# br_pool in plain float32, an output tail by quarters, and down weights on a queue of GpSimd's own

**Trace summary.** The page is one execution under the profiler, slowest core; times in us unless marked ns, Lnnn a source line. Parts: engine busy times, 40 slices in busy tenths (PEclk is TensorE's granted clock), DMA queues, the critical chain, the costliest instruction groups (busy, mean ns, idle before and its releaser), DMA issues.

```text
span 1168.3 us, 17336 instructions
## 1 busy us (share of the span) xinstructions
PE 1029.2 (88%) x6369; PEld 383.8 (33%) x6370; DVE 406.5 (35%) x676; ACT 194.9 (17%) x311; POOL 10.1 (1%) x13
## 2 busy tenths in 40 slices
PE   5999979999899889798979799999798989898885
PEld 1877557422232222222222222322222222222221
DVE  0775594624322222222222222233222213232224
ACT  2675223301101000000000100100000000000002
POOL 0010000000000000000000000000000000000000
PEclk9999989999999989998999999999998989898998
DMA  9997493999999999999999988999999999999994
GB/s 372 389 335 273 167 357 134 402 405 424 421 424 422 425 425 424 425 423 425 424 425 424 424 349 352 427 422 427 422 427 421 426 422 428 421 425 424 424 424 206
DMA packets 66864, 456.12 MB, mean 390 GB/s; under 512 B 7638, under 2 KB 8634, under 8 KB 18682
## 3 DMA queue, kind: packets, MB, share of 16 engines
q1 hardware_dynamic: 64416, 453.14, 93.9%
q10 hardware_dynamic: 2426, 2.67, 0.7%
HBM read 454.73 MB, written 1.05 MB: 390 GB/s over the span
## 4 chain that ended last, share of the span: by engine, by line
DMA 42%; PE 36%; SPq 8%; DVE 7%; ACT 3%; issue 3%; ACTq 0%; DVEq 0%
DMA ring<-in_w_gu 37%; PE ps L773 16%; PE ps L801 7%; SPq L343 5%; DMA late<-in_w_gu 4%; SPq L349 3%; PE ps L757 3%; PE ps L533 1%; PE ps L535 1%; PE ps L534 1%; DVE area L1479 1%; DVE hT L1233 1%; DVE w_lo L1205 1%; PE ps L615 1%; DMA ring<-in_ada_w 1%
## 5 line engine op out<-in xcount | busy, mean ns | idle before, releaser
L773 PE MATMUL ps<-ring,area 128*32 128x512 f32 x2800 | 354.7, 632 | 63.4 <-DMA ring<-in_w_gu 63.4
L1499 DVE TENSOR_TENSOR merged<-merged,ps 128x2048 f32<-128x2048 f32 x33 | 75.5, 2287 | 566.2 <-PE ps L757 566.2
L773 PEld LDWEIGHTS ps<-ring,area 128*32 128x32 f32 x2800 | 76.5, 109 | 325.5 <-issue 203.0
L801 PE MATMUL ps<-late,area 128*64 128x512 f32 x544 | 120.5, 595 | 5.4 <-ACT area L1104 5.4
L1100 ACT ACTIVATE area<-area 128x512 f32<-128x512 f32 x33 | 20.8, 630 | 547.8 <-DVE area L1473 547.8
L757 PE MATMUL ps<-ye,area 64*128 64x512 f32 x272 | 75.2, 675 | 0.7 <-ACT ye L1108 0.7
L717 PE MATMUL ps<-x_sb,area 128*64 128x512 f32 x272 | 65.9, 605 | 0.7 <-DVE area L1448 0.3
L1205 DVE TENSOR_TENSOR w_lo<-ring,w_hi 128x1024 fp32r<-128x1024 f32 x42 | 52.2, 1252 | 33.5 <-ACT w_hi L959 33.4
L801 PEld LDWEIGHTS ps<-late,area 128*64 128x64 f32 x544 | 38.7, 137 | 76.2 <-issue 71.9
L801 PE MATMUL ps<-area 128*64 128x512 f32 x256 | 58.5, 598 | 5.2 <-ACT area L1104 5.2
L773 PE MATMUL ps<-late,area 128*32 128x512 f32 x400 | 51.5, 615 | 10.4 <-DMA late<-in_w_gu 10.4
(11 more groups left out here) (244 smaller groups left out, 876.7 us busy)
## 6 DMA issues: line engine op xcount, KB each, us to landing
ring<-in_w_gu SPq DMA_DIRECT2D x224, 1024.0 KB, 26.0
late<-in_w_dn SPq DMA_DIRECT2D x32, 2048.0 KB, 28.7
late<-in_w_gu SPq DMA_DIRECT2D x32, 1024.0 KB, 27.2
area<-in_w_dn SPq DMA_DIRECT2D x32, 1024.0 KB, 26.6
ring<-in_ada_w SPq DMA_DIRECT2D x24, 1024.0 KB, 8.4
const<-in_w_dn SPq DMA_DIRECT2D x16, 1024.0 KB, 26.4
vu<-in_w_dn SPq DMA_DIRECT2D x16, 1024.0 KB, 26.6
ring<-in_w_in SPq DMA_DIRECT2D x14, 1024.0 KB, 10.4
```

The costliest lines, as they stand in the source:

```text
L773: last = mm(hidden(q, c), xg[:, kk % 4, rows_at:rows_at + PART], both(slot_at(at), q), start=False, stop=(kk == GU_UNITS - 1), skip_group_ ...
L801: last = mm(ps[CAP * h:CAP * h + CAP, DOWN, :], lhs, slot_at(at)[:, r * D + h * BANK:r * D + (h + 1) * BANK], start=(u == 0 and r == 0), s ...
L1499: V.tensor_tensor(yacc[:, :, :], yacc[:, :, :], ps[:, TURN:8, :].rearrange("p (t h) n -> p t (h n)", t=TT), ALU.add)\
```

**Timings so far.**

| | before |
|---|---|
| median of 3 runs | 1171.58 us (1168.51 to 1172.05) |
| the profiled execution's own time | 1170.0 us |
| its span | 1168.3 us |
| TensorE busy | 1029.2 us (88%) |
| VectorE busy | 406.5 us (35%) |
| DMA | 456.12 MB, mean 390 GB/s |
| DMA, stretch 300 to 500 us | 424 GB/s, share 1.01 |
| DMA, stretch 180 to 205 us | 122 GB/s, share 0.35 |

**Computes.**

```python
def hybrid_mixer(h, w_in, pool_w, pool_b, pool_scale, w_br_attn, w_br_pool, w_out):
    p = h @ w_in                                  # 1024 -> 3584
    ...
    attn = stick_breaking_attention(q, k, v)      # 256 wide
    pool = multi_scale_pool(u, pool_w, pool_b, pool_scale)   # 768 wide
    g_attn, g_pool = jnp.split(jax.nn.sigmoid(g), 2, axis=-1)
    merged = g_attn * (attn @ w_br_attn) + g_pool * (pool @ w_br_pool)
    return merged @ w_out

def expert_block(xb, e):
    gu = xb @ w_gu[e] + b_gu[e]                   # 1024 -> 2048, 8 MB an expert
    gate, up = jnp.split(gu, 2, axis=-1)
    gate, up = jnp.minimum(gate, 7.0), jnp.clip(up, -7.0, 7.0)
    act = (up + 1.0) * gate * jax.nn.sigmoid(1.702 * gate)
    return act @ w_dn[e] + b_dn[e]                # 1024 -> 1024, 4 MB an expert

x = x + gate1 * rmsnorm(hybrid_mixer(...), post1_g)
x = x + gate2 * rmsnorm(moe(...), post2_g)
```

**Modification.** Three things. br_pool is no longer split: its units go straight from the ring into plain float32 matmuls on poolT, and a ring slot of it is released when TensorE has used it. From place 2 on, GpSimd asks for the down weights, on a queue of its own and with semaphores of their own; SyncE asks for the gate-and-up weights alone. The sum, the squares, the product with spread, the output and its store are done by quarters (128 rows x 512) instead of halves.

```diff
-SPLIT_UNITS = [u for u, (name, _) in enumerate(MIX_UNITS) if name in ("w_in", "br_pool", "w_out")]
+SPLIT_UNITS = [u for u, (name, _) in enumerate(MIX_UNITS) if name in ("w_in", "w_out")]
...
@@ sync: the experts
-            for n in range(ROUND, 2 * ROUND):
-                e = expert_at(n)
-                down_after(n, e, n % ROUND)
-                gate_up_after(n, e)
-            with sp.Fori(2, EXPERTS // ROUND) as rnd:
+            with sp.Fori(1, EXPERTS // ROUND) as rnd:
                 for r in range(ROUND):
-                    e = expert_at(rnd * ROUND + r)
-                    gate_up_after(rnd * ROUND + r, e)
-                    down_after(rnd * ROUND + r, e, r)
+                    gate_up_after(rnd * ROUND + r, expert_at(rnd * ROUND + r))
...
@@ gpsimd: the experts
+            pool.wait_ge(s["base_ready"], 3)
+            with pool.Fori(1, EXPERTS // ROUND) as rnd:
+                for parity in range(ROUND):
...
+                    for i in range(DN_UNITS):
+                        if parity == 0 and i % 2 == 0:
+                            continue
+                        pool.wait_ge(m["dn_used"], last * DN_UNITS + (i + 1))
...
+                        nc.gpsimd.dma_start(dst, src).then_inc(dn_in[at - GU_UNITS], 16)
...
@@ tensor: br_pool
-            pe.wait_ge(act_lo_ready, 5)
+            pe.wait_ge(s["poolT_ready"], 1)
             pe.wait_ge(s["mod_ready"], 2)
             for i in range(3):
-                project_split("br_pool", i, 4, PB)
+                u = unit_of("br_pool", i)
+                arrived(u)
+                w = slot_of(u).rearrange("p (k n) -> p k n", n=D)
+                for kk in (2 * i, 2 * i + 1):
+                    for t, h in ((0, 0), (1, 0), (0, 1), (1, 1)):
+                        last = mm(ps[:, 4 + 2 * t + h, :], poolT[:, kk, t * P:(t + 1) * P],
+                                  w[:, kk % 2, h * BANK:(h + 1) * BANK], start=(kk == 0), stop=(kk == PB - 1))
...
+                last.then_inc(unit_used, 1)
...
@@ vector: beside br_pool (its split_lo calls, six in all, go too)
-            dve.wait_ge(s["poolT_ready"], 1)
-            act_lo_from(5, poolT, 0, PB)
...
@@ vector: the tail
-            for t in range(TT):
...
-                V.tensor_tensor(yacc[:, t, :], yacc[:, t, :],
-                                ps[:, TURN + 2 * t:TURN + 2 * t + 2, :].rearrange("p h n -> p (h n)"), ALU.add)\
+            for t, h in quarters:
...
+                V.tensor_tensor(half_of(yacc, t, h), half_of(yacc, t, h), ps[:, TURN + 2 * t + h, :], ALU.add)\
                     .then_inc(s["ysum_ready"], 1)
```

More of the change, by code:

```diff
@@ L74 @@
 ROUND = 2
+LARGEST = EXPERTS // 2
 assert SLOTS == GU_UNITS + ROUND * DN_UNITS and EXPERTS % ROUND == 0
-SPLIT_UNITS = [u for u, (name, _) in enumerate(MIX_UNITS) if name in ("w_in", "br_pool", "w_out")]
+SPLIT_UNITS = [u for u, (name, _) in enumerate(MIX_UNITS) if name in ("w_in", "w_out")]
 PARTS, PART_W, PAIRS = 2 * len(SPLIT_UNITS), SLOT_W // 2, 3
@@ L227, in build @@
         unit_in = [sem(f"unit_in{i}") for i in range(SLOTS)]
+        dn_in = [sem(f"dn_in{i}") for i in range(ROUND * DN_UNITS)]
         unit_used = sem("unit_used")
@@ L243, in build @@
                  "act_step", "out_done", "rank_ready", "y_squared", "x1_squared", "yg_ready", "router_done", "partial_ready", "y1_spread", "shift_ready", "logit0_done",
-                 "logit0_ready", "logits_here", "ada_done", "half_scattered", "y_done", "y0_spread", "max_here", "ysum_ready")
+                 "logit0_ready", "logits_here", "ada_done", "half_scattered", "y_done", "y0_spread", "max_here", "ysum_ready", "out_squared")
         s = {n: sem(n) for n in names}
@@ L365, in free_at_first @@
                 elif n == UNITS:
-                    sp.wait_ge(act_lo_ready, 5)
-                    used(sp, "br_attn", 0)
+                    used(sp, "br_pool", 2)
                 elif n == SLOTS - 1:
@@ L388, in gate_up_after @@
                     gate_up(e, j)
[L390 to L400, removed]
             sp.wait_ge(s["base_ready"], 3)
@@ L407, in expert_at @@
                 return sp.value_load(base[0:1, bass.ds(n + (3 * EXPERTS + 1), 1)], min_val=0, max_val=EXPERTS - 1)
-            for n in range(ROUND, 2 * ROUND):
-                e = expert_at(n)
-                down_after(n, e, n % ROUND)
-                gate_up_after(n, e)
-            with sp.Fori(2, EXPERTS // ROUND) as rnd:
+            with sp.Fori(1, EXPERTS // ROUND) as rnd:
                 for r in range(ROUND):
-                    e = expert_at(rnd * ROUND + r)
-                    gate_up_after(rnd * ROUND + r, e)
-                    down_after(rnd * ROUND + r, e, r)
+                    gate_up_after(rnd * ROUND + r, expert_at(rnd * ROUND + r))
             for t in range(TT):
-                sp.wait_ge(s["out_done"], t + 1)
-                sp.dma_start(out[0, t * P:(t + 1) * P, :], tail[:, t, :]).then_inc(x_in, 16)
-            sp.wait_ge(x_in, 16 * (1 + TT))
+                for h in range(2):
+                    own = slice(h * BANK, (h + 1) * BANK)
+                    sp.wait_ge(s["out_done"], 2 * t + h + 1)
+                    sp.dma_start(out[0, t * P:(t + 1) * P, own], tail[:, t, own]).then_inc(x_in, 16)
+            sp.wait_ge(x_in, 16 * (1 + 2 * TT))
         @block.tensor
@@ L442, in project_split @@
                     kk = 2 * i + half
-                    for t, h in ((0, 0), (1, 0), (0, 1), (1, 1)) if name == "br_pool" else ((0, 0), (0, 1), (1, 0), (1, 1)):
+                    for t, h in ((0, 0), (0, 1), (1, 0), (1, 1)):
                         at, ws = slice(t * P, (t + 1) * P), slice(h * BANK, (h + 1) * BANK)
@@ L449, in project_split @@
                         if kk == n_k - 1 and (t, h) != (1, 1):
-                            last.then_inc(s["brP_done"] if name == "br_pool" else s["y_done"], 1)
+                            last.then_inc(s["y_done"], 1)
                     last.then_inc(pair_used, 1)
@@ L634, in _ @@
             last.then_inc(unit_used, 1)
-            pe.wait_ge(act_lo_ready, 5)
+            pe.wait_ge(s["poolT_ready"], 1)
             pe.wait_ge(s["mod_ready"], 2)
             for i in range(3):
-                project_split("br_pool", i, 4, PB)
+                u = unit_of("br_pool", i)
[5 more added lines that the diff above has]
+                                  w[:, kk % 2, h * BANK:(h + 1) * BANK], start=(kk == 0), stop=(kk == PB - 1))
+                        if kk == PB - 1 and (t, h) != (1, 1):
+                            last.then_inc(s["brP_done"], 1)
+                last.then_inc(unit_used, 1)
             def turn_merged(half):
@@ L651, in _ @@
             pe.wait_ge(s["brA_ready"], 4)
-            pe.wait_ge(act_lo_ready, 6)
+            pe.wait_ge(act_lo_ready, 5)
             project_split("w_out", 0, 0, DB)
             turn_merged(1)
-            pe.wait_ge(act_lo_ready, 7)
+            pe.wait_ge(act_lo_ready, 6)
             project_split("w_out", 1, 0, DB)
             ada_summed(2, 6)
-            pe.wait_ge(act_lo_ready, 8)
+            pe.wait_ge(act_lo_ready, 7)
             spread_over(1, 4)
             project_split("w_out", 2, 0, DB)
-            pe.wait_ge(act_lo_ready, 9)
+            pe.wait_ge(act_lo_ready, 8)
             ada_cols(2, 7)
@@ L758, in scatter @@
                                   ye[CAP * h:CAP * h + CAP, :], start=True, stop=True)
-                    if end and t == 0:
-                        last.then_inc(s["half_scattered"], 1)
+                        if end and (t, h) != (1, 1):
+                            last.then_inc(s["half_scattered"], 1)
                 last.then_inc(m["scattered"], 1)
@@ L787, in turn_act, with landed @@
                 last.then_inc(m["turned"], 1)
+            def landed(at, turn):
+                if isinstance(turn, int) and turn == 0:
+                    pe.wait_ge(unit_in[at], 16)
+                else:
+                    pe.wait_ge(dn_in[at - GU_UNITS], 16 * turn)
             def down(g, e, parity):
@@ L795, in down @@
                     if parity or u % 2 == 0:
-                        pe.wait_ge(unit_in[at], 16 * (in_mixer + 1) + 16 * e)
+                        landed(at, e)
                     half, rest = u // 2, u % 2
@@ L1037, in _ @@
             late_loads()
-            split_hi(28, 29)
             gate_block(6)
[L1040 to L1043, removed]
+            split_hi(28, 29, 30)
             for n in range(4):
@@ L1047, in _ @@
                     .then_inc(act_hi_ready, 1)
-            split_hi(37, 38, 39)
+            split_hi(31, 32, 33)
             act.wait_ge(s["ada_done"], 2)
@@ L1052, in _ @@
             A(spread[:, :].rearrange("p (h n) -> p h n", h=2), ps[:, 4:6, :], ACT.Copy).then_inc(s["spread_ready"], 1)
-            split_hi(40, 41)
+            split_hi(34, 35)
             load_table(ACT.Sqrt)
@@ L1111, in _ @@
             for t in range(TT):
[L1112 to L1117, removed]
+                for h in range(2):
```

(102 more changed lines are left out.)

**Effect.** New time over old: 1.0162, so slower.

| | before | after |
|---|---|---|
| median | 1171.82 us (4 runs, 1168.51 to 1172.28) | 1189.36 us (4 runs, 1188.80 to 1192.68) |
| ratio to before, 95% interval | | 1.0162 (1.0135 to 1.0188) |
| profiled execution, span | 1168.3 us | 1187.2 us |
| first gate-and-up product of the first expert | 223.25 us | 217.77 us |
| DMA idle, 640 to 800 us, in time at 424 GB/s | 10.4 us | 22.7 us |

The account below looks back on a forecast made before the run. The prediction took the DMA engines, streaming weights at 424 GB/s, to bound the kernel from about 205 to 1142 us. 1171.6 - 7 (mixer) + 8 (end order) + 4 (idle) - 1 (tail) = 1175.6 us, range 1164 to 1184.

Parts of the forecast that it names:

- Its direction: Whole kernel: forecast slower, 1175.6 us from 1171.6; chances slower 0.45, faster 0.28, within 0.3% 0.27.
- the stream of weights sets the time: From about 205 to 1142 us: the DMA engines, moving 424 GB/s at a share of one, set the time.
- 4 us more idle: Expert with two chunks: its down weights and mostly the next expert's are in already, leaving less to fill the gap.
- 8 us lost: End of the stream: down weights land first, the last gate-and-up unit lands last with the same work behind it.
- 7 us gained: Mixer, 142 to 171 us: 9.1 us of splits leave VectorE's chain; ring unit arrivals may eat some.
- does not take over the bound: TensorE in br_pool: 72 products of about 420 ns become 24 float32 ones of 597 ns, so TensorE does not bound.
- The tail by quarters gives back 1 us: Tail of the kernel: working by quarters makes it 1 us shorter.

**Why the prediction was wrong.**

The main cause: the down weights (the 4 MB of an expert's second product) are asked for an expert earlier and on a queue of their own. There they share the DMA engines with the gate-and-up weights (the 8 MB of the first product) that were asked for before them, and land far ahead of their use; the gate-and-up weights come later for it, and TensorE with them. With the rest of the change and all weights on one queue in the old order the time was 1165.4 us (ratio to before 0.9957); with the second queue it is 1189.4 us (1.0162). About half of these 24 us comes from asking early alone: one queue with each place's down weights ahead of its gate-and-up weights took 1177.1 us (1.0063). The other half comes from the second queue, and not from its being software: everything on GpSimd's one queue took 1166.4 us (0.9963), and the down weights on a second hardware queue, ScalarE's, 1196.1 us (1.0217).

The forecast was 1171.6 - 7 + 8 + 4 - 1 = 1175.6 us, with 1164 to 1184 as the range. Its direction held. The claim that the stream of weights sets the time held up to 1110.7 us, the gap in the middle apart; behind that TensorE's own work sets it. The time lay 5 us above the range. Step by step:

**"4 us more idle" in the expert with two chunks: this step failed.** That expert has more tokens than one chunk holds, so its weights are used twice and its slots come free late, and the stream stands still until they do. The prediction named one mechanism, that the slots for down weights are full when this gap opens, and counted 4 us for it. The idle time grew by 12.3 us, from 10.4 to 22.7 us. With down weights merely asked for early, on one queue, it was 13.1 us, although both that expert's down weights and those of the next are in before the gap there too. What the prediction left out is that the second queue makes TensorE late. Times in us, where the stream stops by the GB/s of 4 us slices:

| | before | one queue, down weights first | after |
|---|---|---|---|
| TensorE's first products in this expert | 671.1 | 674.5 | 687.5 |
| the stream stands still from | 695.6 | 699.3 | 701.2 |
| next gate-and-up request | 704.0 | 707.4 | 718.2 |

From one queue to two, the moment at which the stream has nothing more to fill moves by 2 us and TensorE by 13 us. The stream then waits until TensorE has used the first unit for the second time, and a second, short gap follows near 740 us. TensorE is late because the last gate-and-up unit of the expert before came late. In the kernel after:

```profile
673.55 1.93 PE L768 MATMUL ps<-late,area 128*32 128x512 f32 x8 [3.62 <-DMA late<-in_w_gu]
687.50 9.21 PE L768 MATMUL ps<-ring,area 128*32 128x512 f32 x80
```

With one queue and the down weights first:

```profile
661.64 1.11 PE L787 MATMUL ps<-late,area 128*32 128x512 f32 x8 [1.38 <-DMA late<-in_w_gu]
674.51 3.92 PE L787 MATMUL ps<-ring,area 128*32 128x512 f32 x32
```

These are 11.9 us. The 4.2 MB of one expert's down weights, which overtook that unit, are 9.9 us at 424 GB/s, an estimate from these two figures. Two views show the overtaking. The first is 10 us of the kernel after, 600 to 610 us, in which both queues have work (queue, packets, MB, share of the engines):

```profile
q0 software_dynamic: 191, 2.87, 67.5%
q1 hardware_dynamic: 193, 1.41, 33.7%
```

The two queues move as many packets, but those of the 2 MB requests for down weights carry twice the bytes (15.0 beside 7.3 KB on average), so the new queue takes two thirds of the engines while such a request runs. Where it has requests of 1 MB, from 688 to 692 us, it is 121 packets and 0.86 MB beside 117 and 0.84 MB. The Trainium skill, page "DMA: Bandwidth & Descriptors", section "Queues, rings and completion order", says that each DMA engine takes turns between the queues it has work for, packet by packet; the trace agrees, with 191 beside 193 packets. The second view is the time from asking to landing, in us at the end of each row, kernel after:

```profile
ring<-in_w_gu SPq DMA_DIRECT2D x224, 1024.0 KB, 18.6
late<-in_w_dn POOLq DMA_DIRECT2D x30, 2048.0 KB, 12.4
late<-in_w_gu SPq DMA_DIRECT2D x32, 1024.0 KB, 24.7
```

and in the kernel with one queue and down weights asked for first:

```profile
ring<-in_w_gu SPq DMA_DIRECT2D x224, 1024.0 KB, 26.4
late<-in_w_dn SPq DMA_DIRECT2D x32, 2048.0 KB, 23.8
late<-in_w_gu SPq DMA_DIRECT2D x32, 1024.0 KB, 27.3
```

On one queue 2 MB of down weights wait their turn, 23.8 us. On their own queue they are in after 12.4 us, although they are needed only an expert later.

**"8 us lost" at the end: right in size for the order, and not all of it.** With one queue and the early asking alone the time behind the last landing went from 17.8 to 26.4 us, 8.6 us. In the kernel after it is 28.0 us, 10.4 more than before. There a second limit stands beside the first: having waited for weights in long pieces, TensorE is late itself, and from 1110.7 us to the end it works 76.5 us without waiting for weights. It reaches the last unit at 1161.4 us, 2.2 us after it landed. So holding back only the last expert's down weights, 4.2 MB, gained nothing (1190.7 us, ratio 1.0173).

**br_pool as plain float32 products, 7 us gained, because TensorE "does not take over the bound": mis-sized, and the reason given did not hold.** With one queue and the rest of the change the kernel gained 5 us, br_pool and tail together; in seven profiles with the new mixer the first expert started at 217.2 to 221.3 us, on average 4.1 us before the 223.3 us of before. VectorE did lose its splits. But a plain float32 product of 128x512 is two records in the trace, and the 597 ns with which the prediction priced one is the mean of a record: its row, 16 records and 7.1 us, was of 8 products, 0.89 us each. Twenty-four products were 48 records and 20.8 us, not 24 times 597 ns, 14.3 us, so br_pool's products became the chain themselves. It reads so in the chain of waits of the kernel after:

```profile
140.31 6.97 PE ps L615 x16
147.29 18.04 PE ps L628 x42
165.35 0.70 DVE area L1328
```

where before VectorE's splits and sums stood, from 142 to 171 us. The transposes behind began at 168.15 instead of 171.12 us, 3.0 us earlier. A further 2.5 us lie between there and the first expert, and the granted clock goes with them. Before, TensorE waited on VectorE between its products, and the granted clock sank behind that (us, busy time by engine, PEclk, DMA share, GB/s):

```profile
160.00:170.00 10.00, 7.27 (x24) 5.54 (x24) 9.96 (x11) 3.66 (x4) 0.00 (x0) 0.83 1.02 412
170.00:175.00 5.00, 3.20 (x12) 2.54 (x13) 4.61 (x8) 1.19 (x2) 0.00 (x0) 0.65 0.91 351
175.00:180.00 5.00, 5.00 (x17) 3.91 (x16) 2.56 (x3) 0.00 (x0) 0.00 (x0) 0.67 0.64 233
```

After, with TensorE busy through br_pool, it stays at 1.00, and the products of w_out behind it take 0.23 us each where they took 0.43:

```profile
160.00:170.00 10.00, 8.98 (x27) 4.09 (x25) 5.65 (x8) 4.15 (x5) 0.00 (x0) 1.00 1.03 418
170.00:175.00 5.00, 4.67 (x21) 3.91 (x22) 4.39 (x6) 0.00 (x0) 0.00 (x0) 1.00 1.01 416
175.00:180.00 5.00, 4.79 (x26) 3.76 (x25) 2.13 (x3) 3.30 (x5) 1.81 (x1) 1.00 0.55 226
```

That the clock gives these 2.5 us is read off the two traces, not tested.

**"The tail by quarters gives back 1 us": not seen.** From the end of the last down product to the end of the span it is 12.7 us before and 12.9 us after.

The terms of the profiled execution add up: 5.5 us earlier start, 14.0 us longer stream, 10.4 us more behind it, together the 18.9 us between the spans. Of the 14.0 us, 12.3 are the idle time in the middle; the other 1.7 us are spread over the stream.

**What to carry to other kernels.**

In a kernel bound by its stream of weights, one queue in the order of use is the schedule. A second queue added no bandwidth here (424 GB/s either way), but gave half to two thirds of it to whatever was asked for on it, so put there only what is needed as soon as the rest. Weights that land before their turn are paid for by those whose turn it is: the engine that uses them falls behind while the DMA engines are still busy, and the time is lost where every buffer is full and the stream waits for that engine. When a term at the end is to be won back, look at the last landing that TensorE really waited for: behind it the engine's own work may be the limit.

**What was not expected of the hardware.**

- GpSimd's software queue streamed 385.90 MB at the same 424 GB/s as SyncE's hardware queue, in nearly the same time (1166.4 and 1165.4 us). GpSimd was busy 535 ns for a 2 MB request in the kernel after.
- The granted clock went with how the waits were spread. With one queue and down weights first, TensorE waited for weights in 94 pieces of at most 1.5 us, 85.2 us in all, and the mean clock was 0.980; after, with the same mixer, in 28 pieces of up to 6.4 us, 98.9 us in all, and it was 0.946. Within 660 to 680 us it is 0.74, where two waits of 3.8 and 3.6 us lie. The two levels of the clock are 1.2 and 2.4 GHz; eight records of a gate-and-up unit that take 1.11 us elsewhere took 1.93 us behind such waits.
